# Expert rows of the last two token blocks gathered as one 16 KB row of U and V into four fixed slots

## What was changed

The two tables are laid side by side in memory (a row of U and the row of V of the same expert, 16 KB). In the last two blocks one indirect DMA fetches both for 128 tokens, 2 MB, into one of four slots of 16 KB per partition. The slots stay in place from the third block to the end, with one semaphore count for being free, which TensorE raises after the V products. Slot 0 opens where the third block's extra U slots opened before; slots 1 to 3 lie where the first two blocks' U and V slots lie, and open in two steps at the end of the second block. The first two blocks still gather U and V apart, by doubled indices into a view of the table with 8 KB rows, which takes a second small VectorE operation for each unit.

```diff
+        idx_v = view(arena_c, SG + 1856, 2, TOP).bitcast(U32)
...
-        diag1 = view(arena_c, MG + 1536, VS, P)
-        u3_row = [view(arena_h, 0, D), view(arena_h, D, D), view(arena_c, RU, D), view(arena_c, RU + D, D)]
-        u2_row = [view(arena_h, s * D, D) for s in range(SLOTS)]
-        v2_row = [view(arena_c, RU + s * D, D) for s in range(SLOTS)]
-        diag = view(arena_c, RX, SLOTS, P)
-        act_u2 = view(arena_c, RX + 512, 2, TOP)
-        act_g2 = view(arena_c, RX + 544, 2, TOP)
-        act_w2 = view(arena_c, RX + 576, 2, TOP)
+        diag1 = view(arena_c, MG + 1536, SLOTS, P)
+        uv_row = [view(arena_h, 0, 2 * D)] + [view(arena_c, RU + s * 2 * D, 2 * D) for s in range(SLOTS - 1)]
         idx_cur2 = view(arena_c, SG + 1760, 2, TOP).bitcast(U32)
-        gbc_f = view(arena_c, MG, D)
+        diag = view(arena_h, 2 * D, SLOTS, P)
+        act_u2 = view(arena_h, 2 * D + 512, 2, TOP)
+        act_g2 = view(arena_h, 2 * D + 544, 2, TOP)
+        act_w2 = view(arena_h, 2 * D + 576, 2, TOP)
+        gbc_f = view(arena_h, 3 * D, D)
         sq_f = view(arena_c, MG + 2048, KT, P)
...
+        halves_tab = uv_tab.rearrange("e (h d) -> (e h) d", h=2)
...
+            with pool.Fori(0, PH) as i:
+                for m in range(2):
+                    hold(pool, idx_ready, i * 2 + (m + 1), pool_passed)
+                    for k in range(TOP):
+                        n = m * TOP + k
+                        at = bass.IndirectOffsetOnAxis(ap=idx_cur[:, m, k:k + 1], axis=0)
+                        at_v = bass.IndirectOffsetOnAxis(ap=idx_v[:, m, k:k + 1], axis=0)
+                        hold(pool, u_used, i * 2 * TOP + (n + 1), pool_passed)
+                        s = n % US
+                        pool.indirect_dma_start(out=u_row[s], out_offset=None, in_=halves_tab, in_offset=at)\
+                            .then_inc(u_ready[s], 16)
+                        hold(pool, v_used, i * 2 * TOP + (n + 1), pool_passed)
+                        s = n % VS
+                        pool.indirect_dma_start(out=v_row[s], out_offset=None, in_=halves_tab, in_offset=at_v)\
+                            .then_inc(v_ready[s], 16)
+            def pair_gathers(idx_sem, idx, idx_first, first):
+                with pool.Fori(0, PH // 2) as i:
                     for m in range(2):
-                        hold(pool, idx_sem, i * 2 + (first + m + 1), pool_passed)
+                        hold(pool, idx_sem, i * 2 + (idx_first + m + 1), pool_passed)
                         for k in range(TOP):
                             n = m * TOP + k
                             at = bass.IndirectOffsetOnAxis(ap=idx[:, m, k:k + 1], axis=0)
-                            hold(pool, u_free, i * 2 * TOP + (u_first + n + 1), pool_passed)
-                            s = n % len(u_rows)
-                            pool.indirect_dma_start(out=u_rows[s], out_offset=None, in_=u_tab[0], in_offset=at)\
-                                .then_inc(u_sems[s], 16)
-                            hold(pool, v_free, i * 2 * TOP + (v_first + n + 1), pool_passed)
-                            s = n % len(v_rows)
-                            pool.indirect_dma_start(out=v_rows[s], out_offset=None, in_=v_tab[0], in_offset=at)\
-                                .then_inc(v_sems[s], 16)
-            gathers(PH, idx_ready, idx_cur, u_row, u_ready, u_used, 0, v_row, v_ready, v_used, 0)
-            gathers(PH // 2, idx_ready, idx_cur, u3_row, u2_ready, u2_used, 0, v_row, v_ready, v_used, STEPS, 2 * PH)
-            gathers(PH // 2, idx2_ready, idx_cur2, u2_row, u2_ready, u2_used, PH * TOP, v2_row, v2_ready, v2_used, 0)
+                            hold(pool, uv_used, i * 2 * TOP + (first + n + 1), pool_passed)
+                            s = n % SLOTS
+                            pool.indirect_dma_start(out=uv_row[s], out_offset=None, in_=uv_tab, in_offset=at)\
+                                .then_inc(uv_ready[s], 16)
+            pair_gathers(idx_ready, idx_cur, 2 * PH, 0)
+            pair_gathers(idx2_ready, idx_cur2, 0, PH * TOP)
...
             def unit_on_diag(U, after):
                 for k in range(TOP):
-                    expert(U, k, u2_used, SLOTS - STEPS)
+                    expert(U, k, dotted2, -STEPS)
                     act.wait_ge(w_ready, U * TOP + (k + 1))
-                    act.wait_ge(v_used, U * TOP + (k + 1))
-                    A(diag1[:, k % VS, :], ident[:], ACT.Copy, scale=act_w[:, k:k + 1]).then_inc(diag1_ready, 1)
+                    act.wait_ge(uv_used, U * TOP + (k + 1 - STEPS))
+                    A(diag1[:, k % SLOTS, :], ident[:], ACT.Copy, scale=act_w[:, k:k + 1]).then_inc(diag1_ready, 1)
...
-                    act.wait_ge(u2_used, i * 2 * TOP + (PH * TOP + n + 1 + SLOTS))
+                    act.wait_ge(dotted2, i * 2 * TOP + (PH * TOP + n + 1))
...
-                    act.wait_ge(v2_used, i * 2 * TOP + (n + 1))
+                    act.wait_ge(uv_used, i * 2 * TOP + (PH * TOP + n + 1))
...
                 if s == NORM2_AT + 4:
                     dve.wait_ge(n2_h, 4)
-                    dve.sem_inc(u2_used, SLOTS - US)
+                    dve.sem_inc(uv_used, 1)
+            def indices(U):
+                if U == 2 * PH:
+                    V.tensor_copy(idx_cur[:, 0, :], idx_all[:, U, :]).then_inc(idx_ready, 1)
+                    return
+                chain.step(V.tensor_scalar(idx_v[:, U % 2, :], idx_all[:, U, :], 2, 1, ALU.mult, ALU.add))
+                V.tensor_scalar(idx_cur[:, U % 2, :], idx_all[:, U, :], 2, None, ALU.mult).then_inc(idx_ready, 1)
             chain.step(V.memset(upad1[:, :, PAD + T1:], 0.0))
-            V.tensor_copy(idx_cur[:, 0, :], idx_all[:, 0, :]).then_inc(idx_ready, 1)
+            indices(0)
...
-                        V.tensor_copy(idx_cur[:, (U + 1) % 2, :], idx_all[:, U + 1, :]).then_inc(idx_ready, 1)
+                        indices(U + 1)
+            dve.wait_ge(u_used, STEPS + US)
+            dve.wait_ge(v_used, STEPS + VS - LAG)
+            dve.sem_inc(uv_used, 2)
             for k in range(TOP - LAG, TOP):
                 add_row(2 * PH - 1, 1, k)
             def unit(U, b, after):
                 for k in range(TOP):
                     s = k % SLOTS
-                    dve.wait_ge(u2_ready[s], (U - 2 * PH) * (16 * TOP // SLOTS) + 16 * (k // SLOTS + 1))
-                    row = by_tile(u3_row[s])
+                    dve.wait_ge(uv_ready[s], (U - 2 * PH) * (16 * TOP // SLOTS) + 16 * (k // SLOTS + 1))
+                    row = by_tile(uv_row[s][:, 0:D])
                     V.scalar_tensor_tensor(row, row, 1.0, block_of(h2, b), ALU.mult, ALU.mult,
-                                           accum_out=act_u[:, k:k + 1]).then_inc(u2_used, 1)
+                                           accum_out=act_u[:, k:k + 1]).then_inc(dotted2, 1)
...
-                dve.wait_ge(v_used, U * TOP + (TOP + VS))
+                dve.wait_ge(uv_used, U * TOP + (TOP + SLOTS - STEPS))
...
-            dve.wait_ge(u_used, STEPS + US)
-            dve.sem_inc(u2_used, US)
             dve.wait_ge(v_used, STEPS + VS)
+            dve.sem_inc(uv_used, 1)
             dve.sem_inc(mix1_free, 1)
...
-            dve.wait_ge(u2_used, PH * TOP + SLOTS)
-            dve.sem_inc(v2_used, SLOTS)
...
-                        pe.wait_ge(v_ready[k % VS], (i * 2 + (2 * PH + m)) * (16 * TOP // VS) + 16 * (k // VS + 1))
                         pe.wait_ge(diag1_ready, i * 2 * TOP + (n + 1))
                         for q in range(4):
-                            last = M(ps[4 + q][:], diag1[:, k % VS, :], v_row[k % VS][:, q * 512:q * 512 + 512],
+                            last = M(ps[4 + q][:], diag1[:, k % SLOTS, :], uv_row[k % SLOTS][:, D + q * 512:D + q * 512 + 512],
                                      start=k == 0, stop=k == TOP - 1)
-                        last.then_inc(v_used, 1)
+                        last.then_inc(uv_used, 1)
...
-                    pe.wait_ge(v2_ready[s], i * (32 * TOP // SLOTS) + 16 * (n // SLOTS + 1))
                     pe.wait_ge(diag_ready, i * 2 * TOP + (n + 1))
                     for q in range(4):
-                        last = M(ps[4 * m + q][:], diag[:, s, :], v2_row[s][:, q * 512:q * 512 + 512],
+                        last = M(ps[4 * m + q][:], diag[:, s, :], uv_row[s][:, D + q * 512:D + q * 512 + 512],
                                  start=k == 0, stop=k == TOP - 1)
-                    last.then_inc(v2_used, 1)
+                    last.then_inc(uv_used, 1)
...
+    out["peer_uv"] = np.concatenate([inputs["peer_u"][0], inputs["peer_v"][0]], axis=1)
...
```

More of the change, by code:

```diff
@@ L149, in hybrid_block @@
 def hybrid_block(nc, x, norm1_g, w_in, w_v, w_gk, gk_f_w, gk_f_b, gk_b_w, gk_b_b, onorm_g, w_o, conv_w, conv_b,
-                 ln_g, ln_b, w_pw2, w_out, norm2_g, w_q, keys, u_tab, v_tab, final_g, out):
+                 ln_g, ln_b, w_pw2, w_out, norm2_g, w_q, keys, uv_tab, final_g, out):
     def piece(w, at):
@@ L179, in hybrid_block @@
```

(27 more changed lines are left out.)

## The program it belongs to

```python
def _peer(h, w_q, keys, u_tab, v_tab):
    def block(hb):                       # 128 tokens
        ...
        idx = jnp.take_along_axis(cand_i, best_pos, axis=-1)
        gate = jax.nn.softmax(best_s, axis=-1)
        u = jnp.take(u_tab, idx, axis=0)
        act = jax.nn.gelu(jnp.einsum('thkd,td->thk', u, hb).astype(jnp.float32), approximate=False)
        w = (gate * act).astype(hb.dtype)
        return jnp.einsum('thk,thkd->td', w, jnp.take(v_tab, idx, axis=0))
```

## The kernel as it stood

| what | before |
|---|---|
| median of 3 runs | 4579.15 us (4574.87 to 4579.34) |
| the profiled execution's own time | 4576.65 us |
| its span in the trace | 4573.9 us |
| busy share PE, DVE, POOL, ACT | 81%, 60%, 31%, 19% |
| HBM read | 1525.32 MB, 334 GB/s over the span |
| software DMA queue (the gathers) | 147456 packets, 1073.81 MB |
| largest item in the chain that ended last | DMA into arena_h from peer_u, 7.0% |

### Profiler output for the unedited kernel

How to read it: one execution, slowest core, us unless ns; L and a number is a source line. 1 busy time by engine, 2 the same in 40 slices (tenths; PEclk the granted TensorE clock), 3 DMA queues, 4 the chain that set the end, 5 groups by cost and what they waited for, 6 DMA issues and landing times. The chain is left out here.

```text
span 4573.9 us, 45320 instructions
## 1 busy us (share of the span) xinstructions
PE 3703.6 (81%) x15280; PEld 2382.4 (52%) x15280; DVE 2743.7 (60%) x3996; ACT 873.1 (19%) x2034; POOL 1411.1 (31%) x1038
## 2 busy tenths in 40 slices
PE   6999999999999999676699897510688887677776
PEld 3444459997755677563588784310344443232332
DVE  1322149200599999865766677888676674445444
ACT  1322130100112111242111121111122222212111
POOL 0000000000022322333434444555545454344443
PEclk9999999999999999898799998765899999999999
DMA  3111127788699999999999999998999999999998
GB/s 115 47 64 64 46 84 290 261 301 292 214 365 375 368 414 417 397 406 424 412 406 425 408 425 413 387 359 321 409 412 423 422 397 412 380 414 422 418 418 361
DMA packets 220379, 1530.75 MB, mean 335 GB/s; under 512 B 27607, under 2 KB 33879, under 8 KB 34137
## 3 DMA queue, kind: packets, MB, share of 16 engines
q0 software_dynamic: 147456, 1073.81, 57.7%
q1 hardware_dynamic: 71088, 444.89, 25.3%
q10 hardware_dynamic: 1740, 10.91, 0.6%
HBM read 1525.32 MB, written 4.19 MB: 334 GB/s over the span
## 5 line engine op out<-in xcount | busy, mean ns | idle before, releaser
L1627 PE MATMUL bank<-arena_h,wring 128*128 128x128 f32 (+4 forms) x7808 | 1521.8, 358 | 64.3 <-DVE arena_h L1351 20.8
L1627 PEld LDWEIGHTS bank<-arena_h,wring 128*128 128x128 f32 x7808 | 1154.5, 194 | 427.1 <-issue 153.5
L573 POOL DMA_INDIRECT arena_c<-in_peer_u,arena_c x320 | 499.5, 1561 | 2368.7 <-issue 1272.5
L577 POOL DMA_INDIRECT arena_c<-in_peer_v,arena_c x512 | 673.4, 1315 | 645.6 <-PE bank L1916 173.7
L1295 DVE SCALAR_TENSOR_TENSOR arena_c<-arena_c 128x2048 f32<-128x2048 f32 x256 | 585.6, 2287 | 348.1 <-DMA arena_c<-in_peer_u,arena_c 347.9
L1951 PE MATMUL bank<-arena_c 128*128 128x512 f32 x1024 | 488.4, 626 | 173.9 <-ACT arena_c L921 163.3
L1305 DVE SCALAR_TENSOR_TENSOR arena_o<-arena_c,arena_o 128x2048 f32<-128x2048 f32 x256 | 600.5, 2346 | 3.4 <-ACT arena_c L758 0.9
L1916 PE MATMUL bank<-arena_c 128*128 128x512 f32 x1024 | 484.1, 621 | 121.5 <-ACT arena_c L879 121.4
L1531 DVE SCALAR_TENSOR_TENSOR arena_h<-arena_h,arena_c 128x2048 f32<-128x2048 f32 x128 | 292.6, 2291 | 298.8 <-DMA arena_h<-in_peer_u,arena_c 297.5
L756 ACT ACTIVATE arena_c<-arena_c 128x1 f32<-128x1 f32 x384 | 77.8, 203 | 2031.5 <-DVE arena_c L1295 1552.1
L1951 PEld LDWEIGHTS bank<-arena_c 128*128 128x128 f32 x1024 | 194.8, 198 | 467.5 <-ACT arena_c L921 245.9
(11 more groups left out here) (210 smaller groups left out, 2555.8 us busy)
## 6 DMA issues: line engine op xcount, KB each, us to landing
wring<-in_w_in SPq DMA_DIRECT2D x208, 1024.0 KB
wring<-in_gla_w_o SPq DMA_DIRECT2D x48, 1024.0 KB
wring<-in_conv_w_pw SPq DMA_DIRECT2D x48, 1024.0 KB
wring<-in_w_out SPq DMA_DIRECT2D x48, 1024.0 KB
wring<-in_peer_w_q SPq DMA_DIRECT2D x48, 1024.0 KB
wring<-in_w_v SPq DMA_DIRECT2D x16, 1024.0 KB
arena_c<-in_peer_v,arena_c POOLq DMA_INDIRECT x512, 14.3
arena_c<-in_peer_u,arena_c POOLq DMA_INDIRECT x320
```

Source lines behind the costliest of these rows:

```text
L573: pool.indirect_dma_start(out=u_rows[s], out_offset=None, in_=u_tab[0], in_offset=at)\
L577: pool.indirect_dma_start(out=v_rows[s], out_offset=None, in_=v_tab[0], in_offset=at)\
L1627: last = M(ps[bank][:, at:at + hi - lo], w_tile(slot)[:, k, :], act_in[:, k, lo:hi], start=k == 0, stop=k == KT - 1)
```

## A guess before measuring

The prediction took the gathers to bound the last two blocks. Its terms, -10 (handover), -10 (packets), +11 (unit ends), +3 (third block's start) and +2 (last expert), gave -4 us: 4575 us, range 4538 to 4604.

## On the chip

The edit cost 0.93% of the run time.

The changed kernel takes 4625.12 us (median of 4 runs, 4606.76 to 4628.35) against 4578.01 us; the ratio is 1.0093, 95% interval 1.0069 to 1.0117. It is slower by about 43 us by the ratio (the medians lie 47 us apart), outside the range that was given. The profiled execution was the fastest of the four, 4606.76 us with a span of 4605.0 us, so the trace shows 31 us of the loss. (Spans of single executions differ in where the third block starts: its first dot product came between 3220 and 3238 us in the traces of this study, with no pattern by kernel. From the third block's first dot product to the fourth block's last the traces have 1325.7 us before and 1365.4 after, 40 us more.)

The account below looks back on a forecast made before the run.

Parts of the forecast that it names:

- a sum of five terms: Whole kernel: -10 handover, -10 packets, +11 unit ends, +3 third block's start, +2 last expert, together -4 us.
- The gathers bound the last two blocks: Last two blocks: DMA share 1.00 and 1.01 at 414 and 419 GB/s; same bytes, so only slow queue stretches or cheaper packets win.
- The handover between the blocks: Between the last two blocks: 90 us at 369 GB/s instead of 419 lose 11 us; slots staying in place return about 10.
- Halved packets: Gathers of the last two blocks: at most 0.08 us of an expert's 5 us, 21 us over 256 experts; 10 counted.
- The line through a 512-byte and an 8 KB packet: Fourth block's packets, 26 ns and 313 ns: an estimated 7 ns a packet that doesn't grow with size.
- Sixteen unit ends: Unit ends: both gathers wait for the products, up to 7 us with less queued; 0.7 us each, 11 us cost.
- 1 MB less is queued: At a unit's end, up to 7 us pass in this state, after VectorE's 2.48 us of additions.
- The start of the third block: Its first pairs wait for the second block's last rows, costing 3 us.
- the last expert: At the kernel's end its dot product now waits for its V too, costing 2 us.
- The strongest way to the other side: Queue dry for 2.5 us, one 1 MB transfer, each unit end; packets gain nothing: +40 + 5 - 10, 4614 us; slower 0.29.

## Afterwards

### Why the prediction was wrong

The prediction said 4575 us (4538 to 4604) by a sum of five terms; the kernel took 4625 for 4578 (ratio 1.0093, 1.0069 to 1.0117).

**The main cause.** With U and V of an expert in one slot, two waits come late. The U half is refilled only after the expert's products with V, where it used to be refilled after the dot product: with this alone, the old kernel took 4605 us for 4578 (+27). And the dot product can't start until V has landed too, which puts off the weight, the products and the release of the slot by about one 1 MB transfer (an estimate of 2.5 us, from 419 GB/s): with this alone the old kernel took 4618 us for 4582 (+36), and in the kernel with fixed slots and 8 KB gathers it made 4642 us out of 4596. Away from unit ends neither matters much: there the gathers still kept a DMA share of 1.01. At a unit's end (the figures are those of the one near 4090 us) VectorE waits for the last products and adds four banks (2.48 us), TensorE stands for 5.91 us and then works at the low clock, and GpSimd waits 11.44 us for a slot. The gathers in the queue last less long than that and the 3.1 us from the start of the next gather to its first packet, so nothing moves for 4.3 us. In the last two blocks (3225 to 4540 us) the time in which no packet of the gathers was in work rose from 14 to 59 us, and the DMA share fell from 1.00 and 1.01 to 0.95 and 0.96. When the additions of the fourth block were moved out of the way, so that this pause did not arise there, the changed kernel went from 4625 to 4584 us, and from 3940 to 4540 us the time without a packet fell from 25.4 to 1.6 us.

Step by step from the old kernel to the new one, by the ratios of runs that each change one thing or nearly so: U slots held until the products, 1.0057; then fixed slots in place with the rest of the change's frame, 1.0040; then the dot product waiting for both rows, 1.0133; then one 16 KB gather instead of two of 8 KB, 1.0093. That is +26, -8, +43 and -18 us, each with an interval of 8 to 13 us either way, so that the -8 is not clear of zero.

Point by point:

- *The gathers bound the last two blocks, so only the queue's rate and its gaps count.* Right. In the fourth block 600 us at 403 GB/s, with 430 in undisturbed stretches, leave 600 x (1 - 403/430) = 38 us of lost queue time; before it was 600 x (1 - 419/422) = 4 us. The third block's 634 us give 46 and 12 us likewise.
- *The handover between the blocks gives back about 10 us.* Borne out, but not clear of the noise. Its two dot-product gaps went from 9.8 + 11.1 us to 9.6 + 2.2, 9 us less; a hole of 10.2 us follows three dot products later, as at other unit ends. The old kernel with the late refill and the kernel with fixed slots, 8 KB gathers and a dot product that waits for U alone differ mainly by the fixed slots, and are 8 us apart (ratios 1.0057 and 1.0040, with intervals that overlap).
- *Halved packets save 10 us, at most 21.* The mechanism was right and the size low: 18 us, by two ratios whose intervals just meet. The rate went from 422 to 430 GB/s, 1.9%, and back to 422 with 8 KB rows in the same slots. The line through a 512-byte and an 8 KB packet gave 7 ns a packet; in undisturbed stretches a 16 KB packet took 613 ns and two of 8 KB 627, about 13 ns saved, so the line was low by half and the 21 us were no sure upper bound.
- *Sixteen unit ends cost 0.7 us each, 11 us.* This is the step that failed. The two delays cost 27 and 36 us when each was put alone into the old kernel, 63 together, about 4 us for each unit end. The prediction counted the late refill only ("1 MB less is queued"), gave no working for its 0.7 us, and did not ask how long no slot comes free. That every dot product would wait for V was left at nothing except for the last expert of the kernel (2 us). By the medians this wait cost more than the late refill, 36 us in the old kernel and 43 to 45 in fixed slots against 27, but the intervals of the 36 and the 27 overlap.
- *The start of the third block costs 3 us, the last expert 2 us.* No run has them alone. In the trace VectorE waits 1.56 and 0.89 us for the third block's first two pairs, against 0.35 us and nothing before. The last dot product comes 4.9 us after the one ahead of it, against 5.0, so nothing of the 2 us shows there.
- *The strongest way to the other side: the queue runs dry for 2.5 us at each unit end, 4614 us.* This is nearly what happened: at the 15 ends between two units no packet was in work for 3.5 us on average. But packets did gain, which this way denied. It was given as a way to lose, and then weighed too little.
- *TensorE's clock* was not in the sum. After the pause its granted clock was 0.56 while the first products ran (6.47 us for 3.70 us of work). In the old kernel it was as low there (0.51), and the longer queue bore it. With TensorE kept busy in the fourth block's pauses the changed kernel took 4604 us for 4625 (16 us less by the ratios). As the old kernel bore the low clock, these 16 to 21 us are read as a part of the loss that the two delays open up; a run with TensorE kept busy in the old kernel, which would show it, was not made.

Here are the two stretches that show the clock, first the old kernel's (pause, then first products), then the changed kernel's; the columns at the end are granted clock, DMA share and GB/s:

```profile
4078.00:4083.50 5.50, 0.00 (x0) 0.00 (x0) 5.47 (x7) 0.86 (x3) 1.09 (x2) 0.87 1.00 416
4083.50:4089.00 5.50, 5.41 (x7) 2.31 (x8) 3.56 (x4) 1.84 (x7) 2.06 (x1) 0.51 1.02 423
```

```profile
4089.30:4095.10 5.80, 0.00 (x1) 0.00 (x1) 5.77 (x7) 0.90 (x3) 0.94 (x1) 0.89 1.03 438
4095.10:4101.50 6.40, 6.40 (x9) 2.81 (x10) 3.46 (x4) 1.80 (x6) 0.00 (x0) 0.56 0.80 340
```

In the old kernel the DMA share is still 1.02 while TensorE is slow; in the changed kernel it falls to 0.80 in that stretch.

What stays open: whether, and why, the joint wait costs more beside the late refill (43 us in fixed slots, 36 in the old kernel, with intervals that overlap). With one delay alone in the old kernel the time without a packet grew by only 13 to 15 us from 3225 to 4540 us, where 27 and 36 us were lost; in the fourth block the rate was 410 and 409 GB/s for 419, and what makes up the rest was not traced further. And a run with more slots, which would fill the dry time without touching the pause, was not made.

### What to carry to other kernels

When two transfers with different consumers are put into one slot, ask for both ends of it: the slot opens with the later consumer, and the first consumer starts with the later arrival. Price both against the longest pause of the consumer (here a unit's end), not against the average rate: what counts is whether the gathers still queued at the pause's start outlast it, and the time from the next gather's start to its first packet as well. And if a pause of the consumer empties the queue, moving the work that makes the pause can give most of the loss back without more buffers: here four additions, done three dot products later in the fourth block alone, gave back about 40 us.

### What the runs showed of the hardware

- An indirect DMA of 128 rows of 16 KB makes packets of 16 KB and reached 430 GB/s where 8 KB rows reached 422, both at a DMA share of 1.01; a packet took 613 ns for 313. The Trainium skill, in "DMA: Bandwidth & Descriptors", section "Why small descriptors are slow (HBM only)", names a fixed cost of about 3 bus cycles for each packet, with 32 bytes moved in a cycle. By that, an estimate from that page, 8 KB packets would lose 3 cycles in 259 and 16 KB packets 3 in 515, a gain of 0.6%. The traces agree in direction and show 1.9%, so the measurement decides.
- TensorE's granted clock was at half, the lower of its two levels of 1.2 and 2.4 GHz, for most of the first products after a pause of 5.91 us (means of 0.51 in the old kernel's stretch and 0.56 in the changed one's); six extra matmuls in the pause kept the products at 3.70 us.
- At the changed kernel's 15 unit ends, with the queue empty, the first packet of a gather came 0.7 us after GpSimd was done with its instruction: 1.6 us after its start where the instruction took 0.94 us, and 3.0 to 3.4 us where it took 2.3 to 2.7.
